# B's attention output scaled and copied out of PSUM on ACT instead of DVE, in a two-layer hybrid attention encoder

### Which function is being tuned?

```python
def diff_attend(q, k, v, q_pos, k_pos, table_b, lam, lam_init, subln):
    B, Tq = q.shape[:2]
    s = jnp.einsum('bqhmd,bkhmd->bhmqk', q, k).astype(jnp.float32) * B_DIM ** -0.5
    s = s + rel_bias(q_pos, k_pos, table_b)[:, None]
    mask = (k_pos // CHUNK)[None, :] <= (q_pos // CHUNK)[:, None]
    p = jax.nn.softmax(jnp.where(mask, s, NEG_INF), axis=-1)
    w = p[:, :, 0] - lam * p[:, :, 1]
    o = jnp.einsum('bhqk,bkhe->bqhe', w.astype(v.dtype), v)
    o = rms_norm(o, subln) * (1.0 - lam_init)
    return o.reshape(B, Tq, B_HEADS * B_VDIM)
...
        xp = xp + jnp.concatenate([oa, ob, oc], axis=-1) @ w_out[l]
        xp = xp + swiglu(rms_norm(xp, norm_ffn[l]), w_gate[l], w_up[l], w_down[l])
```

### What was edited?

The eight prompt tiles of each B head (32 units in each layer, 64 in all) have their 128 x 64 product scaled and copied from PSUM to `mixn` by an ACT activation (Copy, with the reciprocal of the sum as its scale). Before, a DVE `tensor_scalar` did it. On ACT it stands after `exps` of the step and `take_T`; on DVE it stood last in the step. A new semaphore `taken_B` counts it. PE, before it writes that half of O again, and `sub_norm` wait on it. Sample tiles, A and C are as before.

```diff
--- before.py
+++ after.py
@@ -883,8 +883,8 @@
         ph.sem(n) for n in ("kp_in", "vp_in", "qpast_zeroed", "qpast_in", "const_in", "ones_set"))
     prepared, scored, biased, exped, inv_ready, weighed, normed = (
         ph.sem(n) for n in ("prepared", "scored", "biased", "exped", "inv_ready", "weighed", "normed"))
-    turned, evacuated, multiplied, oT_ready, turned_back, taken_out, taken_T = (
-        ph.sem(n) for n in ("turned", "evacuated", "multiplied", "oT_ready", "turned_back", "taken_out", "taken_T"))
+    turned, evacuated, multiplied, oT_ready, turned_back, taken_out, taken_T, taken_B = (
+        ph.sem(n) for n in ("turned", "evacuated", "multiplied", "oT_ready", "turned_back", "taken_out", "taken_T", "taken_B"))
     steps, sub_mean, sub_rooted, sub_done, mix_stored = (
         ph.sem(n) for n in ("steps", "sub_mean", "sub_rooted", "sub_done", "mix_stored"))
 
@@ -915,6 +915,12 @@
 
     def direct(g, h, i):
         return g.kind != "B" and i == TP
+
+    def scaled_out(g, h, i):
+        return g.kind == "B" and i < TP
+
+    def normal(g, h, i):
+        return not direct(g, h, i) and not scaled_out(g, h, i)
 
     def to(g, parity, count):
 
@@ -1103,7 +1109,7 @@
                     if c == 0 and g.kind == "B":
                         pe.wait_ge(sub_done, g.j + 1)
                     elif c == 0:
-                        pe.wait_ge(taken_out, before(begin[g.index + 1], lambda *x: not direct(*x)))
+                        pe.wait_ge(taken_out, before(begin[g.index + 1], normal))
                     a, e = chunk_of_mix(c)
                     for x in range(a, e):
                         last = pe.transpose(TR[:, n % 2, (x - a) * P:(x - a + 1) * P], mixn[:, g.index % 2, x, :], k["ident"][:])
@@ -1118,8 +1124,10 @@
                 if u >= 2:
                     if direct(*units[u - 2]):
                         pe.wait_ge(taken_T, before(u - 1, direct))
+                    elif scaled_out(*units[u - 2]):
+                        pe.wait_ge(taken_B, before(u - 1, scaled_out))
                     else:
-                        pe.wait_ge(taken_out, before(u - 1, lambda *x: not direct(*x)))
+                        pe.wait_ge(taken_out, before(u - 1, normal))
                 if i < TP:
                     ks = g.keys(i)
                     for y, (r, x) in enumerate(g.blocks(i)):
@@ -1223,6 +1231,16 @@
                         last = act.activation(mixTb[own, SEQ:TOK], O[own, u % 2, r * P:(r + 1) * P], ACT.Copy)
                     last.then_inc(taken_T, 1)
 
+            def take_B(u):
+                g, h, i = units[u]
+                if not scaled_out(g, h, i):
+                    return
+                if u == begin[g.index]:
+                    act.wait_ge(turned, last_mix[g.index - 2])
+                act.wait_ge(multiplied, u + 1)
+                act.activation(mixn[:, g.index % 2, i, h * HEAD:(h + 1) * HEAD], O[:, u % 2, 0:HEAD], ACT.Copy,
+                               scale=inv[:, 2 * u:2 * u + 1]).then_inc(taken_B, 1)
+
             def sub_root_of(g):
                 act.wait_ge(sub_mean, g.j + 1)
                 act.activation(sub_root[:], sub_ms[:], ACT.Sqrt).then_inc(sub_rooted, 1)
@@ -1236,6 +1254,7 @@
                     exps(u)
                 if 3 <= u <= NU + 2:
                     take_T(u - 3)
+                    take_B(u - 3)
                 for g in groups:
                     if g.kind == "B" and u == begin[g.index + 1] + 5:
                         sub_root_of(g)
@@ -1302,7 +1321,7 @@
 
             def take_out(u, end):
                 g, h, i = units[u]
-                if (i == TP) != end or direct(g, h, i):
+                if (i == TP) != end or not normal(g, h, i):
                     return
                 if u == begin[g.index] and g.index >= 2:
                     dve.wait_ge(turned, last_mix[g.index - 2])
@@ -1311,10 +1330,6 @@
                     dve.tensor_copy(mixn[:, g.index % 2, i, h * HEAD:(h + 1) * HEAD], O[:, u % 2, P:P + HEAD]).then_inc(taken_out, 1)
                     return
                 a = 2 * u
-                if g.kind == "B":
-                    dve.wait_ge(multiplied, u + 1)
-                    dve.tensor_scalar(mixn[:, g.index % 2, i, h * HEAD:(h + 1) * HEAD], O[:, u % 2, 0:HEAD], inv[:, a:a + 1], None, ALU.mult).then_inc(taken_out, 1)
-                    return
                 two = O[:, u % 2, 0:2 * EV].rearrange("p (r n) -> p r n", r=2)
                 if g.kind == "A":
                     dve.wait_ge(exped, a + 2)
@@ -1329,7 +1344,8 @@
             def sub_norm(g):
                 rows_ = mixn[:, g.index % 2, :, :].rearrange("p t (h d) -> p (t h) d", d=HEAD)
                 sq = sub_sq[:].rearrange("p t (h d) -> p (t h) d", d=HEAD)
-                dve.wait_ge(taken_out, before(begin[g.index + 1], lambda *x: not direct(*x)))
+                dve.wait_ge(taken_out, before(begin[g.index + 1], normal))
+                dve.wait_ge(taken_B, before(begin[g.index + 1], scaled_out))
                 then(dve.tensor_tensor(sq, rows_, rows_, ALU.mult))
                 then(dve.tensor_reduce(sub_ms[:], sq, AX.X, ALU.add))
                 dve.tensor_scalar(sub_ms[:], sub_ms[:], 1.0 / HEAD, EPS, ALU.mult, ALU.add).then_inc(sub_mean, 1)
```

### What did one profiled run look like?

The page is one execution under the profiler, slowest core; times in us unless marked ns, Lnnn a source line. Parts: engine busy times, 40 slices in busy tenths (PEclk is TensorE's granted clock), DMA queues, the critical chain, the costliest instruction groups (busy, mean ns, idle before and its releaser), DMA issues. The chain is left out here.

```text
span 3473.9 us, 46962 instructions
## 1 busy us (share of the span) xinstructions
PE 3095.8 (89%) x17558; PEld 2837.4 (82%) x17558; DVE 1623.6 (47%) x3388; ACT 1023.6 (29%) x2029; POOL 15.6 (0%) x22
## 2 busy tenths in 40 slices
PE   0699768997899999999979995889898999999999
PEld 0588767786799999999968895778777999999998
DVE  0455247632244544544546442584224454454454
ACT  1332156652221111111133322575424111111112
POOL 0000000000000000000000000000000000000000
PEclk9899888998899999999989997899899999999999
DMA  7244586754021111111024447768232111111111
GB/s 172 74 142 130 149 187 148 161 132 164 19 67 37 45 46 36 45 45 36 25 94 121 136 139 170 159 153 183 78 117 67 37 38 53 36 38 52 36 36 61
DMA packets 411761, 318.33 MB, mean 92 GB/s; under 512 B 153251, under 2 KB 373871, under 8 KB 411579
## 3 DMA queue, kind: packets, MB, share of 16 engines
q1 hardware_dynamic: 411610, 316.36, 34.4%
HBM read 237.65 MB, written 80.46 MB: 92 GB/s over the span
## 5 line engine op out<-in xcount | busy, mean ns | idle before, releaser
L1620 DVE TENSOR_TENSOR x<-x,ffn_down 128x512 f32<-128x512 f32 x792 | 509.5, 686 | 0.0
L1642 DVE TENSOR_TENSOR ffn_xn<-ffn_xn,ffn_up 128x384 f32<-128x384 f32 x132 | 73.2, 554 | 756.4 <-ACT ffn_xn L1587 756.4
L434 PE MATMUL ffn_up<-ffn_h_hi,ffn_hi_g 128*128 128x384 f32 x1056 | 359.4, 340 | 15.5 <-DVE ffn_h_lo L259 10.9
L435 PE MATMUL ffn_up<-ffn_h_lo,ffn_hi_g 128*128 128x384 f32 x1056 | 358.7, 340 | 0.0
L436 PE MATMUL ffn_up<-ffn_h_hi,ffn_lo_g 128*128 128x384 f32 x1056 | 358.4, 339 | 0.0
L434 PE MATMUL ffn_up<-ffn_h_hi,ffn_hi_u 128*128 128x384 f32 x1056 | 355.2, 336 | 3.2 <-DVE ffn_lo_u L259 3.2
L436 PE MATMUL ffn_up<-ffn_h_hi,ffn_lo_u 128*128 128x384 f32 x1056 | 354.8, 336 | 0.0
L435 PE MATMUL ffn_up<-ffn_h_lo,ffn_hi_u 128*128 128x384 f32 x1056 | 354.8, 336 | 0.0
L434 PE MATMUL prj_acc<-prj_w_hi,prj_h_hi 128*128 128x384 f32 (+2 forms) x864 | 321.3, 372 | 4.3 <-DVE prj_w_lo L259 4.3
L1587 ACT ACTIVATE ffn_xn<-ffn_up 128x384 f32<-128x384 f32 x132 | 64.9, 492 | 859.5 <-PE ffn_up L436 859.5
L435 PE MATMUL prj_acc<-prj_w_lo,prj_h_hi 128*128 128x384 f32 (+2 forms) x864 | 311.7, 361 | 0.0
(11 more groups left out here) (181 smaller groups left out, 5126.3 us busy)
## 6 DMA issues: line engine op xcount, KB each, us to landing
att_kS<-between_qk SPq DMA_DIRECT2D x80, 288.0 KB
ffn_raw_g<-in_w_gate SPq DMA_DIRECT2D x44, 512.0 KB, 3.9
ffn_raw_u<-in_w_up SPq DMA_DIRECT2D x44, 512.0 KB, 5.2
ffn_raw_d<-in_w_down SPq DMA_DIRECT2D x44, 512.0 KB, 5.2
att_qS<-between_qk SPq DMA_DIRECT2D x48, 288.0 KB
prj_w_raw<-in_w_in SPq DMA_DIRECT2D x64, 192.0 KB, 2.7
scratch_mixT<-att_mixTb SPq DMA_DIRECT2D x16, 576.0 KB, 5.3
att_qS<-between_qk SPq DMA_DIRECT2D x64, 144.0 KB
```

Of the source, the lines that this page charges most:

```text
L434: pe.matmul(out, l_hi, r_hi, start=first, stop=False)
L435: pe.matmul(out, l_hi, r_lo, start=False, stop=False)
L1620: dve.tensor_tensor(x, x, down[:, (q * ND + n) % 4, :], ALU.add).then_inc(added, 1)
L1642: dve.tensor_tensor(a32[:, b, :], sg[:, b, :], up[:, b, 1, 0:384], ALU.mult).then_inc(gated, 1)
```

### What were the times without the change?

| | |
|---|---|
| time, median of 3 runs | 3474.89 us (3468.89 to 3482.11) |
| the profiled execution's own time, its span | 3475.69 us, 3473.9 us |
| PE busy | 3095.8 us, 89% |
| DVE busy | 1623.6 us, 47% |
| ACT busy | 1023.6 us, 29% |
| granted TensorE clock, mean | 0.954 |

### What was predicted before the run?

DVE was taken to bound B's first window (66.5 of 77 us), PE the second. 44 copies x 0.20 us = 8.8 us, less about a microsecond, gave 8 us and a forecast of 3467 us, range 3457 to 3476.

### Did it help?

New time over old: 0.9973, so close to no change.

| | before | after |
|---|---|---|
| time, median of 12 runs each | 3475.36 us (3468.89 to 3482.99) | 3466.94 us (3463.33 to 3470.21) |
| ratio, 95% interval | | 0.9973 (0.9964 to 0.9982) |
| the profiled execution's span | 3473.9 us | 3467.8 us |
| DVE busy, instructions | 1623.6 us, 3388 | 1610.7 us, 3324 |
| ACT busy, instructions | 1023.6 us, 2029 | 1037.3 us, 2093 |

A forecast was written before the change was run, and what follows sets the result against it.

The forecast's parts named there:

- The price of a copy on DVE: B's score-pass chain on DVE: a 0.28 us copy overlaps what follows, so it holds DVE for about 0.20 us.
- The other 44 units have DVE running without a gap: B units where DVE had not waited for PE's product before the copy: each gains 0.20 us, 8.8 us in all.
- The 20 copies before which DVE waited for PE: B units, 20 of 64, where PE sets the pace and DVE would wait for the next scores anyway: counted as nothing.
- the microsecond taken off: Deduction of about 1 us from 8.8 us for B units where PE or the exponentials take over the limit.
- ACT takes the copies for nothing: ACT in B: 64 copies of some 0.25 us, wait included, fall into idle time before PE's transposes.
- The way to the other side: ACT's wait for the product delays each of 64 B units by 0.28 us: 18 us more, 3493 us; slower by over 0.5%: 0.03.

### Why was the prediction right, and where its count was off?

The change moved 64 scaled copies of 128 x 64 from DVE to ACT. It was forecast at 3467 us (3457 to 3476), 8 us faster; it measured 3466.94 us, 8.4 us below the 3475.36 us of before, ratio 0.9973 (0.9964 to 0.9982).

**Main cause: each copy stood in DVE's unbroken chain in the wide units (many tiles of keys), and that slot is gone.** From one weighing of the two softmax maps to the next, a wide unit took 3.46 us, and 3.27 us once the copy was off DVE. B's stretch, from its first weighing to its last, was 122.4 and 122.2 us long in the two layers, and 119.9 and 119.2 us after the change. That this time is DVE's was tested the other way round as well: with every copy done twice on DVE the kernel took 3481.77 us against 3474.85 us, and B 127.3 and 125.9 us.

**The price of a copy on DVE, forecast at 0.20 us rather than its length of 0.28 us: right.** The intervals fell by 0.18 to 0.20 us, and a doubled copy added as much. An instruction of 0.28 us whose successor starts 0.20 us after it is worth 0.20 us.

**"The other 44 units have DVE running without a gap": this step failed, the count was too high.** The 20 copies before which DVE waited for PE were left out, and rightly. The prediction looked for a wait before the copy only. Eight of the other 44 copies had none there and still paid nothing:

- Six are of tile 5 (the other two of that tile are among the 20). They are followed at once by narrow units (one to three tiles of keys), where DVE waits for PE, whose long products of the wide tiles come first. DVE only gets ahead and waits it back: with only tiles 5 to 7 on ACT, one interval fell from 2.27 to 2.10 us and the next rose from 3.14 to 3.31 us.
- Two are of tile 1 of the first head of each layer, where DVE waited 0.34 and 0.49 us for ACT's exponentials right behind the copy. Their interval was 3.49 and 3.65 us, and 3.70 us in both layers after.

The kernel with only tiles 5 to 7 on ACT took 3473.41 us (ratio 1.0000), with B at 122.2 and 121.7 us; with only tiles 0 to 4 on ACT it was 3468.48 us, with B at 119.6 and 119.3 us. So 36 copies pay, 36 x 0.20 = 7.2 us, not 8.8 us.

**The traces have 5.5 us of that, and the microsecond taken off was too small.** From the forecast's 8.8 us it should have been 3.3 us. Half of that is the count above. The rest was given back in a few places:

- In each layer 0.2 us where the transposes of the first B group's `mixn` hold PE and ACT (an interval that grew from 3.06 to 3.26 us).
- In layer 0 0.8 us, in an interval that grew from 3.60 to 4.42 us. PE waited 0.61 us in it for the load of the cached keys of B's next head group, which it had not waited for before. The same interval grew by 0.40 us with only tiles 0 to 4 on ACT and by 0.26 us with the copy left out, and not at all in the two kernels where tiles 0 to 4 stayed on DVE.
- In layer 1 0.26 us, in one interval (3.53 us, 3.27 to 3.28 in the two other kernels without these copies on DVE). The granted clock was 0.50 from 2318.5 to 2322.5 us in this trace.
- In the first units of B 0.1 us in each layer. They differ by some tenths from trace to trace whatever the kernel.

The 5.5 us of the traces also hold 0.2 us in each layer from tile 5 of the last head, which DVE waits back right behind the last weighing: at C's first score passes the gain is 2.3 + 2.8 = 5.1 us.

**That the median came out at the forecast to 0.1 us is partly luck.** The three kernels in which B was about equally short in the trace (the change, tiles 0 to 4 alone, no copy at all) measured 0.9973, 0.9982 and 0.9986 of before, which averages to 0.9980, or 7 us, with intervals of about 3 us to each side. The traces put 5.5 us into B; the rest of the 6.1 us between the two profiled spans is made of stretches that the change doesn't touch, of either sign. Among the larger ones are two with a different TensorE clock: from 704 to 711 us the granted clock was 0.76 after, 1.00 before, and C's units lost 1.6 us there; from 940 to 955 us, at the start of the SwiGLU, it was 0.87 after, 0.67 before, and some 1.2 us were won back (PE's matmul at 944 us came 0.20 us earlier than before, the one at 957 us 1.36 us).

**ACT takes the copies for nothing, or nearly.** With the copy left out on both engines the kernel took 3470.10 us (0.9977 to 0.9995 of before, which overlaps the 0.9964 to 0.9982 of the change), and B 119.5 and 118.6 us: 1 us in the traces for 64 instructions of 0.31 us. The copy fills the wait for PE's transposes, which shrank from 0.77 to 0.37 us in a wide unit. The Trainium skill ("ScalarE: Activation LUTs", section "What ACT_TABLE_LOAD costs") gives an activation with immediate scale and bias 186 ns + 0.833 ns an element and 93 ns more for a per-partition pointer operand, 332 ns as an estimate for 64 elements; the traces have 308 ns, against a forecast of 250.

**The way to the other side did not come.** It had ACT's wait for the product lengthen the chain from the transposes to the next exponentials, for 18 us. ACT waited for the product 12 times, 4.0 us in all, and leaving the copies and their waits out shortened B by 1 us only. In the kernel's order PE makes the next transposes behind that same product, so ACT would have waited there anyway.

### What carries over to other kernels?

In this kernel an instruction moved off the busiest engine paid its slot there (0.20 us of a 0.28 us instruction), and only in those loop steps where that engine had no later wait. In a software pipeline find out into which step it falls: the copies of the narrow tiles ran in the steps of the wide ones and paid, those of the widest ran in the steps of the narrow ones and did not. An instruction with no idle time before it may still gain nothing when it is removed, if a wait for another engine stands one step further on.

### What did the runs show of the hardware that was not expected?

- The same 128 x 64 scaled copy out of PSUM took 280 ns on DVE and 308 ns on ACT. The Trainium skill ("VectorE: DVE Perf Modes", section "Specifications") says that VectorE sits closer to SBUF and ScalarE closer to PSUM; at this size, with a per-partition scale and an SBUF destination, that did not make ACT the faster one.
- TensorE's granted clock dropped for some microseconds in one trace and not in the other, in the same C work. A pair of 128x512 score matmuls took 1.20 us after and 0.70 us before. Timeline of PE, after:

```profile
701.57 3.87 PE L1157 MATMUL att_O<-att_pT,att_vp 128*128 128x32 f32 x32
705.26 1.20 PE L1067 MATMUL att_S<-att_kS,att_qS 128*128 128x512 f32 x2
```

and before:

```profile
706.22 0.70 PE L1061 MATMUL att_S<-att_kS,att_qS 128*128 128x512 f32 x2
```

  Windows, before:

```profile
704.00:711.00 7.00, 6.75 (x53) 5.81 (x52) 2.11 (x7) 3.31 (x8) 0.00 (x0) 1.00 0.51 137
```

and after:

```profile
704.00:711.00 7.00, 6.75 (x39) 5.38 (x39) 1.86 (x6) 2.77 (x7) 0.00 (x0) 0.76 0.65 157
```

  PE is busy for the same 6.75 us in both, so busy time alone doesn't show the loss. (The counts, 53 and 39, are not of the same instructions: the window of before takes in more of the small 128x32 products.) Ahead of the drop PE had been busy for all of 701 to 704 us at a granted clock of 1.00, most of it in these small products, and the same products ran before without a drop. One such stretch (1.6 us) is worth a fifth of the 8.4 us of this change, so with one trace of each kernel the stage is to be compared and not the span. What made the clock drop there is open.
